# Embedding columns, sample values in column groups, a folded norm sum and feature-major first values in a hybrid decoder layer

### What is the reference?

```python
def _compress(rows, w1, b1, w2, b2, pe):
    n, L = rows.shape[:2]
    n_sub = L // CMP_STRIDE
    sub = rows[:, :n_sub * CMP_STRIDE].reshape(n, n_sub, CMP_STRIDE, NSA_KV_HEADS, HEAD_DIM)
    first = jnp.einsum('nspgd,pdh->nsgh', sub, w1[:CMP_STRIDE])
    second = jnp.einsum('nspgd,pdh->nsgh', sub, w1[CMP_STRIDE:])
    hid = first[:, :-1] + second[:, 1:] + (jnp.einsum('pd,pdh->h', pe, w1) + b1)
    return jnp.einsum('ncgh,hd->ncgd', jax.nn.gelu(hid), w2) + b2
...
def _sgu(u, v, w_s, b_s):
    ...
    mixed = jnp.einsum('gts,ncsgd->nctgd', w, vb) + b_s[:, :tc].T[None, None, :, :, None]
    return u * mixed.reshape(n, t, D_A)
...
def _cross_attend(h, mk, mv, p):
    n, t = h.shape[:2]
    q = (h @ p['w_xq']).reshape(n, t, XA_HEADS, XA_HEAD_DIM)
    logits = jnp.einsum('nthd,nmhd->nhtm', q, mk).astype(jnp.float32) * XA_HEAD_DIM ** -0.5
    pr = jax.nn.softmax(logits, axis=-1).astype(mv.dtype)
    o = jnp.einsum('nhtm,nmhd->nthd', pr, mv).reshape(n, t, D_MODEL)
    return o @ p['w_xo']
...
def _layer_prompt(x, mem, p, rel_bias):
    h = _rmsnorm(x, p['g_mix'])
    u, v, q, kc, vc, ks, vs, kw, vw, gates = _split_in(h @ p['w_in'])
    a_out, _ = _gmlp_mixer(u, v, p)
    b_out = _nsa_prompt(q, kc, vc, ks, vs, kw, vw, gates, p, rel_bias)
    x = x + _mix_out(a_out, b_out, p)
    mk, mv = _mem_kv(mem, p)
    x = x + _cross_attend(_rmsnorm(x, p['g_xa']), mk, mv, p)
    f, conv_new = _conv_ffn(_rmsnorm(x, p['g_ffn']), jnp.zeros((b, CONV_W - 1, D_FF), x.dtype), p)
    return x + f, ...
```

### What was edited?

- **Embeddings.** The position-embedding product of the compression (64 records at L705 on 32 columns of the array, then a sum over partitions at L717) is dropped. The embeddings are placed as one extra column ahead of and one behind the 64 sub-blocks of the compression input, so the first-layer matmuls (L700) take 2 x 64 columns instead of 2 x 63, and the hidden bias is the sum of two of their output columns.
- **First values.** For the first two tiles of 128 tokens, the selected values (128 columns each) were computed token-major, one matmul per tile, pass and k. Now one matmul of 256 columns with the weights stationary computes both tiles feature-major; VectorE copies the result out, TensorE turns it with two transposes during the last v chunk, and VectorE scales it into place.
- **Sample values in cross-attention.** 16 products with a 128x128 stationary block of values and 4 moving columns become 8 products with 32 stationary columns (the probabilities) and 256 moving columns, head x in column group x, then a copy, two transposes and a copy. The prompt's products now wait for the halves of the values one by one.
- **Third norm.** The 8 matmuls of the sum of squares ahead of the MLP become three VectorE adds and one matmul, placed after the first gate product instead of after the first up product.
- **Mixing result.** Eight VectorE instructions (add and multiply for each of 4 feature blocks) become four, for 3 blocks and for 1.
- Two small evictions of the compressed keys become one.

```diff
-        KCP, KCS = piece(NCMP), piece(NCMP)
+        KC = piece(2 * NCMP).rearrange("p (s n) -> p s n", s=2)
+        KCP, KCS = KC[:, 0], KC[:, 1]
...
-        dein = [work[:, 1024 * v:1024 * (v + 1)].rearrange("p (r q c) -> p r q c", r=2, q=8) for v in range(2)]
-        own = [work[:, 2048 + 1024 * v:3072 + 1024 * v].rearrange("p (g q c) -> p g q c", g=2, q=8) for v in range(2)]
-        hid = [work[:, 4096 + 252 * v:4096 + 252 * (v + 1)] for v in range(2)]
+        dein = [work[:, 1056 * v:1056 * (v + 1)].rearrange("p (r q c) -> p r q c", r=2, q=8) for v in range(2)]
+        own = [work[:, 1056 * (2 + v):1056 * (3 + v)].rearrange("p (g q c) -> p g q c", g=2, q=8) for v in range(2)]
+        hid = [work[:, 1152 + 252 * v:1152 + 252 * (v + 1)] for v in range(2)]
         SCs = work[:SR, 0:C_END]
         PTs = work[:, C_END:C_END + 17 * SR].rearrange("p (b n) -> p b n", b=17)
-        pe_sum = [rms[:, P * v:P * (v + 1)] for v in range(2)]
...
+        XSO = fm_all[:, 2 * R:2 * R + 2 * P]
...
+        V0 = wide[:, 4 * VW:4 * VW + 2 * P]
...
                         for t, (x, n, cols) in enumerate(rest_tiles):
                             if k == 0 and t == 6:
                                 pe.wait_ge(fm_taken, len(units))
+                            if t == 0:
+                                for m, (y, z) in enumerate(PASSES):
+                                    last = nc.tensor.matmul(bank[0][:, 0:2 * P], w[y][:, k - ks_[0], 0:KV], X[z][0][:, k, :], start=k + m == 0, stop=k == KD - 1 and m == 2)
+                                if k == KD - 1:
+                                    last.then_inc(rest_done, 1)
+                            if t < 2:
+                                continue
                             for m, (y, z) in enumerate(PASSES):
                                 last = nc.tensor.matmul(rest_place[t][:n, 0:cols], x[z][:, k, :], w[y][:, k - ks_[0], 0:cols],
                                                         start=k + m == 0 and t not in (1, 3, 5), stop=k == KD - 1 and m == 2, skip_group_check=True)
@@ -663,9 +674,14 @@
                                 last.then_inc(rest_done, 1)
                     last.then_inc(ring.used, 1)
 
-                pe.wait_ge(rest_taken, 4)
+                pe.wait_ge(rest_taken, 3)
                 for c in range(4):
                     w = take_split(at["v"] + c)
+                    if c == 3:
+                        pe.wait_ge(rest_taken, 8)
+                        for t in range(2):
+                            last = nc.tensor.transpose(bank[3][:, P * t:P * (t + 1)], V0[:, P * t:P * (t + 1)], ident[:, :])
+                        last.then_inc(first_turned, 1)
...
                 def turn_v(o):
-                    pe.wait_ge(rest_taken, 9)
+                    pe.wait_ge(rest_taken, 8)
                     if o == 1:
+                        pe.wait_ge(first_taken, 2)
...
                     w1.append([ring.take(pe, at["cmp"] + 2 * v + n) for n in range(2)])
                     for q in range(16):
-                        nc.tensor.matmul(bank[6 + v][:, 0:2 * NCMP], w1[v][q // 8][:, q % 8, :], own[v][:, :, q % 8, q // 8:q // 8 + NCMP], start=q == 0, stop=q == 15)
-                pe.wait_ge(v_act, 3)
-                for v in range(2):
-                    for q in range(16):
-                        rows = slice(32 * (q % 4), 32 * (q % 4) + 32)
-                        last = nc.tensor.matmul(bank[1][rows, P * v:P * (v + 1)], pe_t[:, v, q:q + 1].to_broadcast([P, 32]), w1[v][q // 8][:, q % 8, :],
-                                                start=q < 4, stop=q >= 12)
-                last.then_inc(pe_made, 1)
+                        h = q // 8
+                        to = bank[6 + v][:, 0:130].rearrange("p (g x) -> p g x", g=2)[:, :, h:h + 64]
+                        nc.tensor.matmul(to, w1[v][h][:, q % 8, :], own[v][:, :, q % 8, 2 * h:2 * h + 64], start=q == 0, stop=q == 15, skip_group_check=True)
                 pe.wait_ge(pages_came, 16 * NPAGE)
                 for v in range(2):
 
                     for q in range(16):
                         c = 1 - q // 8
                         to = bank[6 + v][:, S_HID:S_HID + 130].rearrange("p (g x) -> p g x", g=2)[:, :, c:c + 64].rearrange("p g (b c) -> p g b c", b=NPAGE)
-                        nc.tensor.matmul(to, w1[v][q // 8][:, q % 8, :], cmp_pages[v][:, :, q % 8], start=q == 0, stop=q == 15, skip_group_check=True)
-
-                    pe.wait_ge(pe_summed, 1)
-                    nc.tensor.matmul(bank[6 + v][:, 300:301], pe_sum[v], ones[:, 0:1], start=True, stop=True).then_inc(ring.used, 2)
+                        last = nc.tensor.matmul(to, w1[v][q // 8][:, q % 8, :], cmp_pages[v][:, :, q % 8], start=q == 0, stop=q == 15, skip_group_check=True)
+                    last.then_inc(ring.used, 2)
...
                 def sums(m):
 
-                    if m < 3:
-                        pe.wait_ge(n_sq, m + 1)
                     for k in range(KD):
-                        if m == 3 and k % 2 == 0:
+                        if k % 2 == 0:
                             pe.wait_ge(n_sq, m + 1 + k // 2)
                         last = nc.tensor.matmul(norm_bank(m)[:, 0:NQ], ones[:, :], SQ[:, k, :], start=k == 0, stop=k == KD - 1)
                     last.then_inc(n_sum, 1)
...
                 pe.wait_ge(smv_came, 16)
-                for mine in range(2):
-                    if mine:
-                        pe.wait_ge(mv_taken, 2)
-                        pe.wait_ge(mv_taken_a, 2)
-                    for c in range(KD):
-                        x, cols = c // 2, slice(P * c, P * (c + 1))
-                        to = bank[4 + c // 3][:, NQ * (c % 3):NQ * (c % 3 + 1)]
-                        for t in range(2):
-                            if mine:
-                                last = nc.tensor.matmul(to[:, Q_HALO:NQ], MV[:, t, cols], PXO[:, x, t, :], start=t == 0, stop=t == 1)
-                            else:
-                                nc.tensor.matmul(to[:, 0:TS], SMV[:, t, cols], PXS[:, t, 32 * x:32 * x + TS], start=t == 0, stop=t == 1)
-                        if mine and c in (2, 5, 7):
-                            last.then_inc(x_pv, 1)
+                for t in range(2):
+                    for x in range(XH):
+                        rows = slice(32 * x, 32 * x + 32)
+                        last = nc.tensor.matmul(bank[7][rows, 0:2 * P], PXS[:, t, rows], SMV[:, t, 2 * P * x:2 * P * (x + 1)], start=t == 0, stop=t == 1)
+                last.then_inc(xs_done, 1)
+                for c in range(KD):
+                    if c % 4 == 0:
+                        pe.wait_ge(mv_taken, 1 + c // 4)
+                        pe.wait_ge(mv_taken_a, 1 + c // 4)
+                    if c == 3:
+                        pe.wait_ge(xs_copied, 1)
+                        for i in range(2):
+                            last = nc.tensor.transpose(bank[7][:, P * (2 + i):P * (3 + i)], XSO[:, P * i:P * (i + 1)], ident[:, :])
+                        last.then_inc(xs_turned, 1)
+                    x, cols = c // 2, slice(P * c, P * (c + 1))
+                    to = bank[4 + c // 3][:, NQ * (c % 3):NQ * (c % 3 + 1)]
+                    for t in range(2):
+                        last = nc.tensor.matmul(to[:, Q_HALO:NQ], MV[:, t, cols], PXO[:, x, t, :], start=t == 0, stop=t == 1)
+                    if c in (2, 5, 7):
+                        last.then_inc(x_pv, 1)
...
-                            if j == 0 and s == 0:
-                                sums(2)
+                            if j == 0 and s == 1:
+                                folded_sums(2)
...
+                dve.wait_ge(consts_came, 16 * len(consts))
                 for v in range(2):
                     dve.wait_ge(fm_taken, 7 + v)
+                    copy(dein[v][:, :, :, 0:66:65], pe_t[:, v])
                     rows = FM[:, v, 0:SEQ].rearrange("p (c q r) -> p r q c", q=8, r=2)
                     for r in range(2):
-                        last = copy(dein[v][:, r], rows[:, r])
+                        last = copy(dein[v][:, r, :, 1:65], rows[:, r])
                     last.then_inc(split_made, 1)
...
                 for t in range(9):
                     if t == 4:
                         low(at["v"] + 1)
+                    if t == 1:
+                        continue
                     if t < 8:
 
-                        dve.wait_ge(rest_done, t // 2 * 2 + 2 if t < 6 else t + 1)
+                        dve.wait_ge(rest_done, (1, 0, 3, 3, 5, 5, 6, 7)[t])
                     else:
                         done(at["rest"] + 2)
                     of = rest_place[t]
-                    if t < 8:
-                        w = KV if t < 2 else 2 * KV
+                    if t == 0:
+                        last = copy(V0, bank[0][:, 0:2 * P])
+                    elif t < 8:
+                        w = 2 * KV
                         last = ts(VT[:, t, 0:w], of[:, 0:w], rs[:, t:t + 1], None, ALU.mult)
```

(52 more changed lines are left out.)

### Where does the old version spend its time?

How to read it: one execution, slowest core, us unless ns; L and a number is a source line. 1 busy time by engine, 2 the same in 40 slices (tenths; PEclk the granted TensorE clock), 3 DMA queues, 4 the chain that set the end, 5 groups by cost and what they waited for, 6 DMA issues and landing times.

```text
span 433.8 us, 8528 instructions; the slowest of 8 cores (429.8 to 433.8 us)
## 1 busy us (share of the span) xinstructions
PE 420.3 (97%) x3539; PEld 392.7 (91%) x3539; DVE 220.5 (51%) x579; ACT 133.4 (31%) x280; POOL 40.0 (9%) x61
## 2 busy tenths in 40 slices
PE   8999999999998899999999999999999999999994
PEld 8899999999994587889999978899999999999993
DVE  1994965654857787446341354323533333333334
ACT  3437120028715576652123443200200000000012
POOL 0103000049010000390000000000000000000000
PEclk9999999999998999999999999979999999999998
DMA  7996946879973000008979755628688888888821
GB/s 197 313 315 73 273 103 158 262 220 277 262 242 108 2 2 2 4 2 284 316 230 280 221 178 190 222 71 274 199 295 290 293 288 293 283 286 280 296 85 51
DMA packets 26686, 86.95 MB, mean 200 GB/s; under 512 B 5005, under 2 KB 6873, under 8 KB 25736
## 3 DMA queue, kind: packets, MB, share of 16 engines
q1 hardware_dynamic: 23048, 74.81, 54.3%
q0 software_dynamic: 2480, 10.49, 8.9%
q10 hardware_dynamic: 1120, 1.11, 0.9%
HBM read 82.23 MB, written 3.64 MB: 198 GB/s over the span
## 4 chain that ended last, share of the span: by engine, by line
PE 91%; DVE 5%; issue 2%; ACT 1%; POOL 0%; DVEq 0%; POOLq 0%
PE ps L1045 19%; PE ps L538 12%; PE ps L567 10%; PE ps L1053 9%; PE ps L660 6%; PE ps L1005 5%; PE ps L949 5%; PE ps L804 3%; PE ps L544 2%; PE ps L813 2%; PE ps L714 2%; PE ps L700 2%; PE ps L622 2%; PE ps L1026 2%; PE ps L774 1%
## 5 line engine op out<-in xcount | busy, mean ns | idle before, releaser
L1045 PE MATMUL ps<-from_compression,weight_ring 128*128 128x134 f32 x704 | 84.3, 277 | 0.4 <-issue 0.4
L1045 PEld LDWEIGHTS ps<-from_compression,weight_ring 128*128 128x128 f32 x704 | 82.3, 189 | 0.6 <-issue 0.6
L1074 DVE TENSOR_TENSOR weights_low<-weight_ring,weights_high 128x1024 fp32r<-128x1024 f32 (+2 forms) x23 | 27.3, 1185 | 49.1 <-ACT weights_high L1569 46.9
L1053 PE MATMUL ps<-biases,weight_ring 128*128 128x134 f32 x352 | 43.6, 277 | 0.0
L1569 ACT ACTIVATE weights_high<-weight_ring 128x1024 fp32r<-128x1024 f32 (+2 forms) x25 | 25.6, 1028 | 56.1 <-PE ps L660 25.7
L1053 PEld LDWEIGHTS ps<-biases,weight_ring 128*128 128x128 f32 x352 | 41.7, 190 | 0.0
L1795 ACT ACTIVATE values<-values,small 128x134 f32<-128x134 f32 x22 | 9.0, 407 | 103.0 <-DVE values L1525 103.0
L1517 DVE TENSOR_TENSOR values<-ps,root 128x134 f32<-128x134 f32 x22 | 6.5, 298 | 53.3 <-PE ps L1045 53.2
L538 PE MATMUL ps<-from_compression,weight_ring 128*128 128x134 f32 x256 | 30.0, 278 | 0.0
L538 PEld LDWEIGHTS ps<-from_compression,weight_ring 128*128 128x128 f32 x256 | 29.7, 189 | 0.2 <-DVE from_compression L1442 0.2
L567 PE MATMUL ps<-tokens_high,weights_low 128*128 128x388 f32 (+2 forms) x80 | 22.4, 322 | 0.0
(11 more groups left out here) (355 smaller groups left out, 859.3 us busy)
## 6 DMA issues: line engine op xcount, KB each, us to landing
weight_ring<-in_w_up SPq DMA_DIRECT2D x22, 512.0 KB, 5.4
weight_ring<-in_w_gate SPq DMA_DIRECT2D x22, 512.0 KB, 5.3
weight_ring<-in_w_down SPq DMA_DIRECT2D x22, 512.0 KB, 5.5
weight_ring<-in_w_fm SPq DMA_DIRECT2D x12, 512.0 KB, 10.4
weight_ring<-in_w_mk SPq DMA_DIRECT2D x8, 512.0 KB, 9.9
weight_ring<-in_w_o SPq DMA_DIRECT2D x8, 512.0 KB, 7.0
weight_ring<-in_w_xq SPq DMA_DIRECT2D x8, 512.0 KB, 5.4
weight_ring<-in_w_mv SPq DMA_DIRECT2D x8, 512.0 KB, 5.2
```

Source lines behind the costliest of these rows:

```text
L1045: last = nc.tensor.matmul(bank[2 * s + j % 2][:, 0:NQ], w[:, k, :], HN[:, k, :], start=k == 0, stop=k == KD - 1)
L1053: last = nc.tensor.matmul(bank[4 + o // 2][:, NQ * (o % 2):NQ * (o % 2 + 1)], w[:, 0, P * o:P * (o + 1)], ACTS[(j - 1) % 3], start=j == 1 ...
L1074: tt(to, ring.at(i), high, ALU.subtract).then_inc(w_low_v, 1)
```

### How fast was the old version?

| what | value |
|---|---|
| device time, median of 3 runs (range) | 434.34 us (434.33 to 436.93) |
| device time of the profiled execution | 435.63 us |
| its span, slowest core (all cores) | 433.8 us (429.8 to 433.8) |
| TensorE matmul busy | 420.3 us (97%), 3539 records |
| VectorE / ScalarE / GpSimd busy | 220.5 (51%) / 133.4 (31%) / 40.0 us (9%) |
| share of TensorE in the chain that ended last | 91%, VectorE 5%, issue 2%, ScalarE 1% |
| longest waits of TensorE by line | L804 1.5 us, L544 1.1, L752 1.0 (for VectorE's L1276), L784 1.0 |
| VectorE's product for the first MLP activations (L1531) | starts at 311.08 us, takes 0.30 |

### Did it help?

Run time went down by 1.1%.

| | before | after |
|---|---|---|
| device time, median | 434.78 us (6 runs) | 430.98 us (6 runs) |
| ratio of the times, 95% interval | | 0.9893 (0.9872 to 0.9914) |
| profiled execution | 435.63 us | 430.75 us |
| spans of its cores | 429.8 to 433.8 us | seven at 419.8 to 421.5, one at 428.6 us |
| TensorE busy on the slowest core | 420.3 us, 3539 records | 409.5 us, 3421 records |

The account below looks back on a forecast made before the run. TensorE was taken to bound every touched stage; savings of 2.0 + 1.9 + 2.4 + 0.5 + 0.55 = 7.35 us, less 0.3 for VectorE's copies, took 434.34 to 427.3 us, range 424.8 to 430.3.

Parts of the forecast that it names:

- The bound: Whole kernel: TensorE, busy 97% of the span with 91% of the chain of waits, so each removed record saves its pace.
- Embeddings, 2.0 us: Compression: dropping the 64-record embedding product (1.88 us) and four L717 records, less about 0.1 for extra columns, saves 2.0 us.
- First values, 1.9 us: L660: 48 narrow records become 24 of 0.12 us, saving 2.4 us, less four transpose records of 0.11, so 1.9.
- Sample values in cross-attention, 2.4 us: 4-column products, 3.87 us: sixteen 32-column records should take half of L998's 1.90, transposes 0.45, saving 2.4 us.
- Norm sum, 1.6 us removed and 1.1 given back as a wait: Third norm before the MLP: sum falls from 1.83 to about 0.25 us, a new 1.1 us wait leaves 0.5 saved.
- Four VectorE instructions fewer for the mixing result, 0.55 us: Mixing result: four fewer VectorE instructions save about 0.55 us of the 1.0 that TensorE waits for it.
- 0.3 us for VectorE's added copies: VectorE's added copies: an allowance of 0.3 us against the summed saving.
- My strongest case for the other side: VectorE or weight stream binds once TensorE runs ahead, new cross-engine waits return all savings: about 435 us; no separate chance.

### Why was the prediction right in its way and too large in its size?

**The main cause of the measured outcome.** The change made the usual core about 11 us faster, and 6 to 9 us of that were missing on one core of the eight, once on two, in each of four executions; the slowest core is the time. VectorE's scalings of the turned first values stand in its order ahead of adds and copies on which TensorE waits. In the profiled execution the transposes' signal came 3.2 us late on core 1, the adds slipped beside a product of GpSimd, where one took 3.54 us instead of 0.69, TensorE waited 4.4 us, and its lower clock afterwards cost 2.7 us more. Core 2 had the late signal without the collision and lost 1.1 us. With only those scalings moved behind the adds and copies, the kernel took 423.7 to 424.8 us instead of about 430.5, ratio to the kernel before 0.9755 instead of 0.9893. What the usual core gained beyond the forecast comes mainly from TensorE's clock: 16 products with 4 columns each went, and with them a fall of the clock that had cost seven of eight cores 1.6 to 3.3 us.

Step by step:

- **The bound: TensorE is 97% busy, so every removed record shortens the kernel.** Right for seven cores: core 6 was busy 14.0 us less (420.2 to 406.1) and its span 13.2 us shorter, and the seven spans are 8.7 to 13.2 us shorter. Core 1, the slowest, was busy 10.8 us less and its span only 5.2 us shorter, as new waits stood beside the removed work.
- **Embeddings, 2.0 us.** Measured 2.4 on core 6: from L700 to the first score product 16.95 us before (112.01 to 128.96), 14.53 after (108.93 to 123.46). The two extra columns cost nothing that shows (7.38 us before and after), and the page products became 0.3 us cheaper.
- **First values, 1.9 us.** The products of that stage fell from 25.69 to 23.21 us on core 1, and the two transposes cost 0.22, so 2.3. With this part alone put back, the usual core took 2.0 us more. I had reckoned with four transpose records; there are two.
- **Sample values in cross-attention, 2.4 us.** The work was sized well: from the first of these products to the next projection it was 7.16 us before and 5.00 after, so 2.2, on the one core that ran at full clock before. The 3.87 us that the term started from holds some of the lower clock already; at full clock the old products took 3.47. What was missing is the clock. On the other seven cores TensorE fell to 1.2 GHz around these products, and the stretch took 8.80 to 10.45 us before. This is the term that was mis-sized most: 3.8 to 5.5 us instead of 2.4. With this part alone made in the kernel before, all eight cores needed 5.00 us and the time was 430.0 to 430.7. The profile before had shown it: a mean of 404 ns for the records of 130 columns at L1026, the prompt's products behind them, where 134 columns take 277 elsewhere, and a granted clock of 0.91 over 260 to 300 us on core 1.
- **Norm sum, 1.6 us removed and 1.1 given back as a wait.** The mechanism was right: the wait is 1.2 us, the gain 0.4 against 0.5. Its sum was not clean, as activations at 311.4 + 0.4 us and a down product due at 310.5 make a wait of 1.3 us and leave 0.3; the measured values lie between.
- **Four VectorE instructions fewer for the mixing result, 0.55 us.** Right: 2.17 us of VectorE in the chain of core 6 became 1.65. The small score products behind it (L752) took 5.86 us on core 6 before and 4.35 after, since the clock no longer fell there on that core. It fell there on seven of eight cores before and on three (0, 5 and 7) after. That this is the change's work is not shown: with the sample values' part alone, whose code up to this point is that of before, it fell on two of eight. On core 6 the terms and this clock add up to about 12.5 of its 13.2 us.
- **0.3 us for VectorE's added copies.** This is the step that failed. The copies themselves are that cheap; their place in VectorE's order is not. I priced the new instructions and not the new dependence, that of VectorE's later work on a TensorE signal. My strongest case for the other side named it ("the new cross-engine waits give back all that is saved") but gave it no share of the sum.

Two unpriced effects of opposite sign, more clock on seven cores and a new wait on one, left 4.6 us of the 7.0, and the time near the upper end of the range. That they cancelled so far is luck: the sum was nearly right for the work and gives the gain of no core, as seven gained more and core 1 less.

What stays open: why TensorE's signals come late. In the trace's records they are up to 4.5 us late between 88 and 104 us in every profile looked at with GpSimd's page gathers, the kernel before included (up to 2.1 us), on cores 0 to 3 only. With the gathers replaced by one plain transfer they were on time on all eight cores. That is one profile, the edit also moved GpSimd's later loads, and the mechanism between gather and signal was not tried. In the other executions of the kernel after, which left no profile, that the slow core had the same wait is inferred from its going away with the new order. With the first values' part put back, one execution of three had core 1 at 434.3 us, for a reason not known.

### What carries over to other kernels?

When a part of work is moved into a round trip (TensorE makes, VectorE copies, TensorE turns, VectorE scales), place the last step behind everything in that engine's order on which the bottleneck waits, as far back as its own reader allows; the instruction's price is small, its wait is inherited by all behind it. On eight cores look at every core's span: this change gained 11 us on seven of them and was worth 4.6. And before pricing a stage from its records, compare the mean of its records with the same shape elsewhere: here 404 ns against 277 meant that the clock was low, and removing what it fell on gave back more than the work.

### What did the hardware show that I had not expected?

- The granted clock fell to 0.5 (1.2 GHz) with TensorE busy for 20.00 of 20 us: it fell 2 to 4 us after the first of 32 records with a 128x128 weight load and 4 moving columns each. These take 3.5 us at full clock. It fell on seven of eight cores of the kernel before, and on all eight with the products put back in the kernel after. In the five kernels profiled without them it stayed at 1.00 in this stretch on every core. Which property of these records matters was not tried. The Trainium skill, page "TensorE: Matmul & The Clock Gate", section "What's actually happening", says that the clock is set by how busy the array has been recently; the half clock after the 4.4 us wait agrees with it, while in this stretch the clock fell with no gap between the records, 20.00 us busy of 20.
- A signal of TensorE can come over 3 us after the record's end with the engine running on: on core 1 of the kernel after the transposes' came 3.2 us late, and TensorE meanwhile ran most of the 24 products behind them at their usual 0.12 us each, with one gap of 0.5 us. The latest of such signals, in the kernel with the first values as before, came 4.5 us late.
- A VectorE add of 0.69 us took 3.54 us beside a GpSimd product of 2.38 us, and ended 0.57 us after it. On core 3 of the kernel after with its 4-column products put back it took 3.45 us beside one of 2.36.
